# One decoder layer on eight cores: six places for the weight stream, a reordered tail, and decode values in two passes

## The chip, the cores and the metric

The kernel runs on the 8 cores of one Trainium2 chip, each with its own copy of the program and its own inputs. The metric is the device time of the slowest core in microseconds; runs of one kernel are compared by their median. The profile shows one execution on its slowest core, core 0 here; the other cores' records are there too and are used where they differ.

## What is computed

One layer of a decoder, on a prompt of 2048 tokens and on 8 sequences of 4 new tokens. Cut to what matters:

```python
hn = rmsnorm(h, g) ; q, k, v, u, vm = split(hn @ w_in)      # 1024 -> 5 * 512
o_sb  = stick_breaking(q, k, v, bias)   # sigmoids of scores, suffix products over all keys, 8 heads
o_mlp = gelu(u) * (causal_weights @ gelu(vm) + b)           # chunks of 128 tokens
h = h + concat(rmsnorm(o_sb), rmsnorm(o_mlp)) @ w_out
gate, up = rmsnorm(h) @ w_up ; h = h + (gelu(conv3(gate)) * up) @ w_down     # 2816 wide
h = h + sigmoid(rmsnorm(h) @ w_ple_gate) * (p @ w_ple_proj) ; y = rmsnorm(h)
```

The new keys, the values `v` and `vm` of the new tokens and the last convolution rows are outputs as well.

## The kernel before

Each core owns 256 prompt tokens and one decode sequence. With two halo rows, two rows for convolution state and the four decode tokens that makes N = 264 columns (`DEC0:N` are the decode tokens). Features lie on partitions. Weights come in chunks of 512 KB, numbered: K0..3, V 4..7, Q 8..11, U 12..15, VM 16..19, then OUT, UP, PROJ, DOWN, GATE. Every product is made of three matmuls (`split`, L612): ScalarE (ACT) rounds a tensor to a high part, VectorE (DVE) takes the rest as a low part, and TensorE (PE) adds high x high, low x high and high x low.

The program has five stretches.

1. **Own projections**, to about 98 us: K, V, Q, U, VM for the own 264 columns. For V and VM the tokens are the stationary operand and 512 weight columns move; the decode tokens are a stationary operand of 4 columns. K and V weights stay in SBUF. Q, U and VM chunks pass through four places (`s_land`, `stream_at`), chunk n in place n % 4; the SyncE queue (SP), which issues all weight and x loads in program order, waits before U chunk c until Q chunk c is used, and before VM chunk c until U chunk c is used (`load_w`, L371). The stores of k and v go out on the same queue between U and VM.
2. **64 units**, n = 0..63: 8 key tiles (j = n // 8) by 8 heads (head = n % 8). In a unit PE makes the scores of head n, half of the projection of the next tile's keys or values, the transposes `turns(n-2)` of the weighted products (L796), the other half of the projection, and in every second unit the sums with the values (L811). ACT makes two sigmoids (`rest`, `beta`), DVE a scan over `rest`, GpSimd (POOL) the product `beta` (`weigh`, L542). The transposed block leaves bank 3 by ACT in even units and by DVE in odd ones (`turn_out`). Spread over a tile's units: the squares of the tile after next (`square_rows`, ACT L1104, on rows that SP loads once the values two tiles back are made), their inverse root on POOL (`root_of`, L499 to L506) and its row on PE (`root_row`, L640). In unit 9 ACT takes a square root for the MLP group's norm (`om`), whose bank 7 the halo transposes (L827) need next.
3. **The last tile** (units 56 to 63): nothing is left to project; PE makes the MLP half of the output projection instead (`mlp_half`), then `sb_half` for the attention half.
4. **Output norm, then the ConvFFN**: h is made block by block, PE follows with gate 0, up 0, gate 1, ...; `sum_h` and a matmul with `mean` (L1026) give the next norm.
5. **Down, gate of the embedding, final norm.**

Order within an engine is the order in the code; waits are semaphores. `OUT_BANK`, `PROJ_BANK` and `bank[j % 4]`, `bank[4 + j % 3]` give the PSUM banks of stretches 3 to 5.

Of the kernel before, what the change touches and what calls it, by code (L numbers as in the profile page):

```python
# [15 lines left out]
P = 128  # L16
# [33 lines left out]
EXTRA = 2  # L50

# [11 lines left out]
def f32(ap):  # L63
    return ap.bitcast(F32)


def build_program():
# [76 lines left out]
    rs_cols = small("rs_cols", [P, GROUPS])  # L144
    rs = small("rs", [P, N])
# [23 lines left out]
    stream_at = [r_p, r_p + 2 * KB, r_ks + 2 * KB, r_u]  # L169
# [6 lines left out]

    x_row = {g: at(f"x_row{g}", o, [P, DM]) for g, o in ((0, r_t), (1, r_a), (EXTRA, r_o + 1024), (3, r_f), (4, r_a))}
# [62 lines left out]
    def sems(names):  # L240
# [3 lines left out]
    s_landed = [sem(f"s_landed{n}") for n in range(4)]  # L244
# [6 lines left out]
    filled, page_index, far_made, minus_made, few_q_set, few_set = sems("filled page_index far_made minus_made few_q_set few_set")  # L251
# [3 lines left out]
    k_ready, k_out, v_ready, v_out, v_dec_ready, v_dec_done = sems("k_ready k_out v_ready v_out v_dec_ready v_dec_done")  # L255
    q_ready, q_used, q_out, q_hi_done, q_lo_done, u_ready, u_used, u_out, u_done, vm_ready, vm_used, vm_done = sems(
        "q_ready q_used q_out q_hi_done q_lo_done u_ready u_used u_out u_done vm_ready vm_used vm_done")
    ws_masked, mixed_ready, mixed_biased, om_done, om_squared, om_summed, om_inv, om_scaled = sems(
        "ws_masked mixed_ready mixed_biased om_done om_squared om_summed om_inv om_scaled")
# [49 lines left out]

    def own_loads(n):  # L310
        return sum(m % 4 == n % 4 for m in range(Q0, n + 1))
# [24 lines left out]
    def split_of(n):  # L336
        if n < Q0:
            return w_hi[n], w_lo[n]
        if n < OUT0:
            return s_hi[n % 4], s_lo[n % 4]  # L340
        return b_hi[(n - OUT0) % RING], b_lo[(n - OUT0) % RING]

    def land_of(n):
        if n < Q0:
            return w_land[n]
        if n < OUT0:
            return s_land[n % 4]
# [20 lines left out]
    with ctx, nc.Block() as block:  # L368

        @block.sync  # L370
        def _(sp):  # L371
            def load_w(n):
                if n < Q0:
                    sp.dma_start(land_of(n)[:, :], weights[n]).then_inc(w_landed[n], 16)
                elif n < OUT0:
                    if U0 <= n < VM0:
                        sp.wait_ge(*((q_used, n - U0 + 1) if n < U0 + 3 else (q_ready, 4)))
                    elif n >= VM0:
                        sp.wait_ge(*((u_used, n - VM0 + 1) if n < VM0 + 3 else ready("u3")))
                    sp.dma_start(land_of(n)[:, :], weights[n]).then_inc(s_landed[n % 4], 16)  # L380
# [5 lines left out]
            def load_rows(g):  # L386
# [3 lines left out]
                rows = DEC + HALO + STATE if g == EXTRA else P  # L390
# [24 lines left out]
            load_w(U0)  # L415
            load_rows(3)
            load_rows(4)
            for c in range(1, 4):
                load_w(U0 + c)
# [5 lines left out]
            sp.wait_ge(v_dec_done, 1)  # L425
# [4 lines left out]
            sp.wait_ge(vm_used, 1)  # L430
# [43 lines left out]
        def _(pool):  # L474
# [4 lines left out]
            nc.gpsimd.iota(lane[:, :], [[0, PAGES]], base=0, channel_multiplier=1).then_inc(page_index, 1)  # L479
# [1415 lines left out]
```

## Time and profile before

| | |
|---|---|
| runs | 680.97 us median of 3 (679.53, 680.97, 730.69) |
| the profiled execution | 678.34 us; span of core 0: 676.8 us |
| spans of the other cores | 670.2 to 675.9 us |
| PE / DVE / ACT / POOL busy | 93 / 67 / 53 / 36 % of the span |
| mean granted TensorE clock | 0.978 on core 0, 0.975 to 0.991 on the others (1.0 is 2.4 GHz, 0.5 is 1.2 GHz) |
| DMA | 85.37 MB, 126 GB/s mean |

TensorE is busy in nearly all of the span, so what counts are its waits, the matmuls that it is given and its clock. A busy share is a mean over five stretches that differ.

### The profile page before, as it was taken

The page shows a single profiled execution, that of the slowest core. Times are in us where ns is not written, and L with a number is a line of the kernel's source. Part 1 is how long each engine was busy: PE and PEld are TensorE (multiplying, and loading weights), DVE is VectorE, ACT ScalarE, POOL GpSimd, SP SyncE. Part 2 cuts the span into 40 slices and gives each one's busy share as a digit, 9 for nine tenths or more (in the row PEclk, how much of TensorE's full clock was granted, in tenths as well). Part 3 has the DMA queues.
Part 4 walks back from the last instruction along what each step waited for, and adds up shares of the span by engine and source line. Part 5 has one row for each costly group of instructions (what it writes and reads, how often), then busy time and mean ns, then how long its engine had stood idle before and what let it go on. Part 6 is the DMA issues. An engine that isn't in the chain of part 4 may idle for free.

```text
span 676.8 us, 14534 instructions; the slowest of 8 cores (670.2 to 676.8 us)
## 1 busy us (share of the span) xinstructions
PE 629.8 (93%) x4709; PEld 558.3 (82%) x4709; DVE 453.2 (67%) x707; ACT 359.8 (53%) x580; POOL 244.8 (36%) x401
## 2 busy tenths in 40 slices
PE   3999799989999989999999888799999999999983
PEld 3889579788787968878788777699999999999983
DVE  3557406858757676685847985599988888455564
ACT  4747335556464553646437652547655557434342
POOL 0101003536538467466724442415544443000001
PEclk9999799989999998999999999899999999999998
DMA  8929502041412515115133300646555655555301
GB/s 216 319 85 219 195 9 88 2 156 47 141 37 79 168 33 187 32 35 184 37 124 125 142 1 2 248 156 178 177 179 185 187 184 175 178 184 186 98 1 64
DMA packets 31168, 85.37 MB, mean 126 GB/s; under 512 B 3944, under 2 KB 12008, under 8 KB 30968
## 3 DMA queue, kind: packets, MB, share of 16 engines
q1 hardware_dynamic: 28536, 76.06, 35.8%
q0 software_dynamic: 2560, 8.39, 4.2%
q8 instruction: 41, 0.67, 0.4%
q14 instruction: 31, 0.25, 0.1%
HBM read 82.24 MB, written 2.20 MB: 125 GB/s over the span
## 4 chain that ended last, share of the span: by engine, by line
PE 78%; DVE 7%; issue 4%; DMA 4%; POOL 3%; ACT 2%; SPq 1%; DVEq 0%; ACTq 0%; POOLq 0%
PE bank L613 21%; PE bank L614 20%; PE bank L615 20%; PE bank L811 4%; PE bank L796 3%; PE bank L750 3%; PE bank L751 2%; DVE rest L1494 2%; DMA s_land<-weights 2%; DVE b_lo L1385 1%; DMA x_row<-x_rows 1%; DMA x_land<-x_own 1%; POOL pages L546 1%; POOL beta L542 1%; PE bank L640 1%
## 5 line engine op out<-in xcount | busy, mean ns | idle before, releaser
L1494 DVE TENSOR_TENSOR_SCAN rest<-rest 128x256 f32<-128x256 f32 x128 | 90.7, 749 | 49.8 <-ACT rest L1191 47.2
L613 PE MATMUL bank<-hn_hi,b_hi 128*128 128x264 f32 x416 | 120.6, 290 | 3.4 <-DVE hn_lo L1653 1.6
L542 POOL TENSOR_TENSOR beta<-beta,rest 128x512 f32<-128x512 f32 x64 | 75.2, 1175 | 130.4 <-DVE rest L1494 129.6
L615 PE MATMUL bank<-hn_hi,b_lo 128*128 128x264 f32 x416 | 119.1, 286 | 0.0
L614 PE MATMUL bank<-hn_lo,b_hi 128*128 128x264 f32 x416 | 119.0, 286 | 0.0
L1385 DVE TENSOR_TENSOR b_lo<-b_land,b_hi 128x1024 fp32r<-128x1024 f32 x84 | 102.8, 1243 | 13.6 <-ACT b_hi L1093 13.6
L1191 ACT ACTIVATE rest<-bank,minus_bias 128x512 f32<-128x512 f32 x64 | 44.0, 688 | 90.7 <-PE bank L751 74.2
L613 PE MATMUL bank<-x_hi,w_hi 128*128 128x256 f32 (+1 forms) x256 | 76.3, 298 | 11.8 <-DVE w_lo L1379 11.8
L1093 ACT ACTIVATE b_hi<-b_land 128x1024 fp32r<-128x1024 f32 x84 | 83.9, 1046 | 0.0
L613 PEld LDWEIGHTS bank<-hn_hi,b_hi 128*128 128x128 f32 x416 | 79.4, 191 | 5.2 <-issue 5.1
L614 PEld LDWEIGHTS bank<-hn_lo,b_hi 128*128 128x128 f32 x416 | 79.6, 191 | 0.1
L615 PEld LDWEIGHTS bank<-hn_hi,b_lo 128*128 128x128 f32 x416 | 79.2, 190 | 0.0
L614 PE MATMUL bank<-x_lo,w_hi 128*128 128x256 f32 (+1 forms) x256 | 73.4, 287 | 0.0
L615 PE MATMUL bank<-x_hi,w_lo 128*128 128x256 f32 (+1 forms) x256 | 73.3, 286 | 0.0
L613 PEld LDWEIGHTS bank<-x_hi,w_hi 128*128 128x128 f32 x256 | 49.9, 195 | 11.8 <-issue 11.8
L613 PE MATMUL bank<-w_hi,x_hi 128*128 128x512 f32 x136 | 56.5, 416 | 0.0
L615 PE MATMUL bank<-w_hi,x_lo 128*128 128x512 f32 x136 | 53.7, 395 | 0.0
L614 PE MATMUL bank<-w_lo,x_hi 128*128 128x512 f32 x136 | 53.6, 394 | 0.0
L614 PE MATMUL bank<-f_lo,b_hi 128*128 128x262 f32 x176 | 50.0, 284 | 0.0
L613 PE MATMUL bank<-f_hi,b_hi 128*128 128x262 f32 x176 | 49.9, 283 | 0.0
L614 PEld LDWEIGHTS bank<-x_lo,w_hi 128*128 128x128 f32 x256 | 49.8, 195 | 0.0
L615 PE MATMUL bank<-f_hi,b_lo 128*128 128x262 f32 x176 | 49.8, 283 | 0.0
(246 smaller groups left out, 1531.9 us busy)
## 6 DMA issues: line engine op xcount, KB each, us to landing
b_land<-weights SPq DMA_DIRECT2D x84, 512.0 KB, 4.6
x_row<-x_rows SPq DMA_DIRECT2D x16, 512.0 KB, 6.7
x_land<-x_tiles SPq DMA_DIRECT2D x7, 1024.0 KB, 5.7
s_land<-weights SPq DMA_DIRECT2D x12, 512.0 KB, 9.9
w_land<-weights SPq DMA_DIRECT2D x7, 512.0 KB, 10.9
x_land<-x_own SPq DMA_DIRECT2D x4, 264.0 KB, 8.8
x_res<-x_own SPq DMA_DIRECT2D x1, 1056.0 KB, 5.1
y_out<-y_sb SPq DMA_DIRECT2D x1, 528.0 KB, 2.7
```

Source lines behind the costliest of these rows:

```text
L542: nc.gpsimd.tensor_tensor(beta[n % 3][:, :, :], beta[n % 3][:, :, :], rest[n % 3][:, :, 1:TILE + 1], ALU.mult).then_inc(weighed, 1)
L613: nc.tensor.matmul(out, stat_hi, mov_hi, start=first, stop=False)
L614: nc.tensor.matmul(out, stat_hi, mov_lo, start=False, stop=False)
L615: return nc.tensor.matmul(out, stat_lo, mov_hi, start=False, stop=last)
L750: nc.tensor.matmul(out, q_hi[:, p, e, tokens], held, start=True, stop=False)
L751: last = nc.tensor.matmul(out, q_lo[:, p, e, tokens], held, start=False, stop=j > 0)
L796: last = nc.tensor.transpose(bank[3][:, kb * TILE + i * P:kb * TILE + (i + 1) * P], beta[n % 3][:, i, kb * P:(kb + 1) * P], ident[:, :])
L811: last = nc.tensor.matmul(bank[4][HD * e:HD * e + HD, 0:TILE], v[j % 2][:, kb, (2 * p + e) * HD:(2 * p + e + 1) * HD], aT[(2 * q + e) % 3] ...
L1093: nc.scalar.activation(split_of(n)[0][:, :], land_of(n)[:, :], ACT.Copy).then_inc(b_hi_done, 1)
L1191: nc.scalar.activation(rest[n % 3][:, :, 0:TILE], z, ACT.Sigmoid, bias=minus_bias[:, head:head + 1], scale=-1.0).then_inc(rest_out, 1)
L1385: nc.vector.tensor_tensor(lo[:, :], land_of(n)[:, :], f32(hi[:, :]), ALU.subtract).then_inc(b_lo_done, 1)
L1494: nc.vector.tensor_tensor_scan(back, back, back, rest[n % 3][:, i, TILE:TILE + 1], ALU.mult, ALU.min).then_inc(scanned, 1)
```

## The change

Places and loads: six places for Q, U and VM instead of four, so that U0 and U1 need no used chunk. The rows of x that give the norm are loaded in a slightly other order. The first x piece is issued first; ACT runs a one-column copy before it waits for data. Decode values (V and VM): the 4 high columns, 28 columns of zeros and the 4 low columns form one stationary operand `x_dec` of 36 columns. Per k, one matmul of it with the high weights and one of the 4 high columns with the low weights replace three; rows 32 to 35 of the bank then hold low x high, which ACT copies out and DVE adds (`add_decode`). For V these 16 matmuls stand after all of V. Units: `square_rows` moves from heads 1 and 3 to heads 0 and 2, `high_x`/`low_x` and half of `low_keys` move by a head, `root_of` stands before `weigh`. Last tile: `mlp_half` stands before `turns`, all eight `turn_out`s are ACT's, `sb_half`s are reordered around the last `turns`, the eighth uses bank 7. ConvFFN: gate 0 and up 0 are interleaved over k, with new bank numbers.

```diff
-    stream_at = [r_p, r_p + 2 * KB, r_ks + 2 * KB, r_u]
+    stream_at = [r_p, r_p + 2 * KB, r_ks + 2 * KB, r_u, r_q, r_q + 2 * KB]
+    x_dec = small("x_dec", [P, KD, 32 + DEC], F32R)
...
+    STREAM = (4, 5, 0, 1, 2, 3, 0, 1, 2, 3, 0, 1)
+    def slot_of(n):
+        return STREAM[n - Q0]
+    def q_or_u_used(n):
+        if n < U0:
+            return (q_used, n - Q0 + 1) if n < U0 - 1 else (q_ready, 4)
+        return (u_used, n - U0 + 1) if n < VM0 - 1 else ready("u3")
...
-    OUT_BANK = (5, 6, 0, 1, 2, 3, 4, 5)
-    PROJ_BANK = [7] + [(JF - 4 + mt) % 4 for mt in range(4)]
+    OUT_BANK = (5, 6, 0, 1, 2, 3, 4, 7)
+    MAIN, UP = (5, 6, 2, 3), (0, 1, 4)
+    def turned_out(n):
+        last_tile = UNITS - HEADS
+        if n >= last_tile:
+            return turned_out_act, last_tile // 2 + n - last_tile + 1
+        return (turned_out_dve if n % 2 else turned_out_act), n // 2 + 1
...
-                    if U0 <= n < VM0:
-                        sp.wait_ge(*((q_used, n - U0 + 1) if n < U0 + 3 else (q_ready, 4)))
-                    elif n >= VM0:
-                        sp.wait_ge(*((u_used, n - VM0 + 1) if n < VM0 + 3 else ready("u3")))
+                    earlier = [m for m in range(Q0, n) if slot_of(m) == slot_of(n)]
+                    if earlier:
+                        sp.wait_ge(*q_or_u_used(earlier[-1]))
...
+            sp.dma_start(x_land[0][:, 0:2, :], x_own[:, 0:2, :]).then_inc(x_own_landed[0], 16)
             sp.dma_start(cols[:, :], columns).then_inc(cols_loaded, 16)
             sp.dma_start(w_land[0][:, 0:BANK], weights[0, :, 0:BANK]).then_inc(k0_landed, 16)
-            sp.dma_start(x_land[0][:, 0:2, :], x_own[:, 0:2, :]).then_inc(x_own_landed[0], 16)
...
+                if n % 8 in (4, 5) and n // 8 + 2 < TILES:
+                    root_of(n // 8 + 2, n % 8 - 4)
                 weigh(n)
...
+            def decode_rows(out, n, k):
+                hi, lo = rows_of(n, k % 2)
+                if k == 0:
+                    nc.tensor.matmul(out[0:32 + DEC, :], x_dec[:, k, :], hi, start=True, stop=False)
+                last = nc.tensor.matmul(out[0:DEC, :], x_dec[:, k, 0:DEC], lo, start=False, stop=False)
+                if k > 0:
+                    last = nc.tensor.matmul(out[0:32 + DEC, :], x_dec[:, k, :], hi, start=False, stop=k == KD - 1)
+                return last
...
-                    last = split(bank[4][0:DEC, :], *x_of(0, k, DEC0, N), *rows_of(V0 + c, kk), k == 0, k == KD - 1)
+            pe.wait_ge(x_dec_made, 3)
+            for k in range(KD):
+                last = decode_rows(bank[4], V0 + k // 2, k)
...
+                elif n < UNITS:
+                    mlp_half(head)
+                if 2 <= n < UNITS:
                     turns(n - 2)
                 if n < UNITS - HEADS:
                     project(j + 1, head, 1)
-                elif n < UNITS:
-                    mlp_half(head)
...
                 if n == UNITS:
+                    turns(n - 2)
+                    sb_half(4, (0,))
                     sb_half(0, (0,))
                     sb_half(1, (0,))
                 if n == UNITS + 1:
-                    sb_half(0, (1,))
-                    sb_half(1, (1,))
-                    for mt in range(2, 5):
-                        sb_half(mt, (0, 1))
+                    sb_half(2, (0, 1))
+                    for mt in (4, 0, 1):
+                        sb_half(mt, (1,))
+                    turns(n - 2)
+                    sb_half(3, (0, 1))
...
+            for k in range(KD):
+                pe.wait_ge(hn_lo_done, k + 1)
+                for side, out, freed in ((0, bank[MAIN[0]], block_in(MAIN[0])), (1, bank[UP[0]], block_in(UP[0]))):
+                    last = split(out[:, 0:N], *block_of(UP0 + side, k), hn_hi[:, k, :], hn_lo[:, k, :], k == 0, k == KD - 1)
...
+            act.wait_ge(filled, 1)
+            nc.scalar.activation(scratch[:, :], half_power[:, 0:1], ACT.Copy)
             act.wait_ge(cols_loaded, 16)
...
+                if g == 3:
+                    nc.scalar.activation(vm_dec[:, :], bank[3][32:32 + DEC, :], ACT.Copy, scale=rs_cols[32:32 + DEC, EXTRA:EXTRA + 1]).then_inc(dec_low_out, 1)
...
-                if n >= 2 and n % 2 == 0:
+                if n >= 2 and (n % 2 == 0 or n - 2 >= UNITS - HEADS):
                     turn_out(n - 2)
...
-                    if head == 1:
-                        square_rows(groups_of(j + 2)[0])
-                    if head in (2, 3):
-                        high_x(j + 2, head - 2)
-                    if head == 3:
-                        square_rows(groups_of(j + 2)[0] + 1)
+                    if head in (0, 2):
+                        square_rows(groups_of(j + 2)[0] + head // 2)
+                    if head in (2, 4):
+                        high_x(j + 2, head // 2 - 1)
...
+            def add_decode(rows, out, count):
+                dve.wait_ge(dec_low_out, count)
+                nc.vector.scalar_tensor_tensor(rows[:, :], out[0:DEC, :], rs_cols[0:DEC, EXTRA:EXTRA + 1], rows[:, :], ALU.mult, ALU.add).then_inc(dec_added, 1)
```

On SP, after the first x tile is issued, stand before (`s_land_105`..`108` are the four places; `x_row` are rows for the norm):

```order
L414 DMA x_land_114<-x_tiles 128x8x256
L380 DMA s_land_105<-weights 128x1024
L391 DMA x_row_118<-x_rows 128x1024
L391 DMA x_row_119<-x_rows 128x1024
L380 DMA s_land_106<-weights 128x1024
L380 DMA s_land_107<-weights 128x1024
L380 DMA s_land_108<-weights 128x1024
L421 DMA k_out<-kT 512x1x256
```

and now (`s_land_112` and `_113` are the third and fourth place, which no Q chunk used):

```order
L440 DMA x_land_121<-x_tiles 128x8x256
L417 DMA x_row_126<-x_rows 128x1024
L406 DMA s_land_112<-weights 128x1024
L406 DMA s_land_113<-weights 128x1024
L417 DMA x_row_127<-x_rows 128x1024
L406 DMA s_land_110<-weights 128x1024
L406 DMA s_land_111<-weights 128x1024
L448 DMA k_out<-kT 512x1x256
```

U0 and U1 stand ahead of every wait for a used chunk; U2 and U3 keep their waits and stand right before the stores, as before.

On ACT, in units 8 and 9, stand before (`rest`, `beta` are a unit's sigmoids, `x_row` the square, `rs` the root of unit 9):

```order
L1191 ACTIVATE rest_150<-bank,minus_bias 128x2x256
L1194 ACTIVATE beta_153<-bank,consts_sb 128x512
L1200 ACTIVATE aT_154<-bank 128x512
L1191 ACTIVATE rest_148<-bank,minus_bias 128x2x256
L1194 ACTIVATE beta_151<-bank,consts_sb 128x512
L1104 ACTIVATE x_row_122,square_sum<-x_row_122 128x1024
L1265 ACTIVATE rs<-bank,eps 128x264
```

and now:

```order
L1248 ACTIVATE rest_158<-bank,minus_bias 128x2x256
L1251 ACTIVATE beta_161<-bank,consts_sb 128x512
L1257 ACTIVATE aT_162<-bank 128x512
L1155 ACTIVATE x_row_130,square_sum<-x_row_130 128x1024
L1248 ACTIVATE rest_156<-bank,minus_bias 128x2x256
L1251 ACTIVATE beta_159<-bank,consts_sb 128x512
L1320 ACTIVATE rs<-bank,eps 128x264
```

The square, and its wait for a load, moved ahead of unit 9's sigmoids.

On PE, in unit 62 of the last tile, stand before (L750/L751 are scores, L796 the transposes of unit 60, `mlp_hi` the MLP half):

```order
L750 MATMUL bank0<-keys1_143,q_hi_140 128x256
L751 MATMUL bank0<-keys1_143,q_lo_141 128x256
L796 MATMUL bank3<-ident_sb_43,beta0_151 128x128 x4
L613 MATMUL bank5<-mlp_hi_195,b_hi6_171 128x264
L614 MATMUL bank5<-mlp_lo_196,b_hi6_171 128x264
```

and now the end of the twelve matmuls of the MLP half, and what follows:

```order
L637 MATMUL bank5<-mlp_hi_203,b_hi6_179 128x264
L638 MATMUL bank5<-mlp_lo_204,b_hi6_179 128x264
L639 MATMUL bank5<-mlp_hi_203,b_lo6_189 128x264
L836 MATMUL bank3<-ident_sb_43,beta0_159 128x128 x4
L851 MATMUL bank4<-aT1_163,v1_153 64x256
```

The twelve matmuls now stand between the scores and the transposes.

## Rows read from the trace of the kernel before

**Rows 1.** Waits of TensorE, whole span: total us, times, longest.

```profile
PE bank L613 <- DVE w_lo L1379: 11.8, 1, 11.8
PE bank L796 <- DVE aT L1500: 6.0, 5, 2.0
PE bank L613 <- DVE s_lo L1379: 5.0, 2, 4.1
PE bank L640 <- POOL rs_cols L506: 3.8, 3, 2.2
PE bank L827 <- ACT rs L1265: 2.1, 1, 2.1
```

**Rows 2.** Windows, TensorE, core 0: us, busy (count), granted clock, DMA share, GB/s.

```profile
66.00:80.00 14.00, 9.94 (x43) 0.76 0.60 208
...
250.00:300.00 50.00, 47.75 (x332) 0.97 0.25 82
...
450.00:637.00 187.00, 187.00 (x1546) 1.00 0.58 179
```

**Rows 3.** Timeline, ScalarE, start: start us, us, what, [idle before].

```profile
8.25 1.28 ACT L1133 ACT_TABLE_LOAD   x1 [8.25 <-DMA x_land<-x_own]
...
10.10 1.32 ACT L1088 ACTIVATE w_hi<-w_land,cols 128x512 fp32r<-128x512 f32 x2
```

**Rows 4.** Timeline, VectorE: low part of K chunk 1.

```profile
14.21 1.41 DVE L1379 SCALAR_TENSOR_TENSOR w_lo<-w_land,cols,w_hi 128x512 fp32r<-128x512 f32 x2 [1.13 <-ACT w_hi L1088]
```

**Rows 5.** Timeline, TensorE: V stage, its root row, first matmul of Q.

```profile
26.70 0.40 PE L613 MATMUL bank<-w_hi,x_hi 128*4 128x512 f32 x1
...
27.40 0.40 PE L613 MATMUL bank<-w_hi,x_hi 128*128 128x512 f32 x1
...
37.88 0.61 PE L640 MATMUL bank<-ident_sb,rs_cols 128*128 128x128 f32 x4
...
43.47 0.28 PE L613 MATMUL bank<-x_hi,s_hi 128*128 128x264 f32 x1
```

**Rows 6.** Timeline, GpSimd: the first root is ready.

```profile
32.38 0.20 POOL L506 TENSOR_TENSOR rs_cols<-guess,guess_sq 128x3 f32<-128x3 f32 x1
```

**Rows 7.** Timeline, SP queue: U1 to U3, then VM0 to VM3 issued.

```profile
49.56 6.25 SPq L380 DMA_DIRECT2D s_land<-weights  x3
...
59.80 8.92 SPq L380 DMA_DIRECT2D s_land<-weights  x4
```

**Rows 8.** Timeline, ScalarE: high part of VM0.

```profile
70.44 1.33 ACT L1088 ACTIVATE s_hi<-s_land,cols 128x512 fp32r<-128x512 f32 x2 [4.53 <-DMA s_land<-weights]
```

**Rows 9.** Timeline, TensorE: first matmul of VM, core 0, then core 7.

```profile
72.37 0.77 PE L613 MATMUL bank<-s_hi,x_hi 128*128 128x512 f32 x1 [4.06 <-DVE s_lo L1379]
...
72.01 0.47 PE L613 MATMUL bank<-s_hi,x_hi 128*128 128x512 f32 x1 [3.11 <-DVE s_lo L1379]
```

**Rows 10.** Timeline, ScalarE, unit 9, and the square of unit 25.

```profile
142.46 0.69 ACT L1191 ACTIVATE rest<-bank,minus_bias 128x512 f32<-128x512 f32 x1 [2.96 <-PE bank L751]
...
144.52 1.06 ACT L1104 ACTIVATE x_row<-x_row 128x1024 f32<-128x1024 f32 x1 [0.79 <-DMA x_row<-x_rows]
...
227.72 1.06 ACT L1104 ACTIVATE x_row<-x_row 128x1024 f32<-128x1024 f32 x1 [2.34 <-DMA x_row<-x_rows]
```

**Rows 11.** Timeline, TensorE: halo transposes of unit 9.

```profile
147.72 0.41 PE L827 MATMUL bank<-ident_sb,halo_b 128*128 128x128 f32 x2 [2.11 <-ACT rs L1265]
```

**Rows 12.** Timelines, unit 25: GpSimd's product, TensorE's transposes of it.

```profile
226.57 1.09 POOL L542 TENSOR_TENSOR beta<-beta,rest 128x512 f32<-128x512 f32 x1 [1.65 <-DVE rest L1494]
...
234.76 0.60 PE L796 MATMUL bank<-ident_sb,beta 128*128 128x128 f32 x4
```

**Rows 13.** Windows, all engines, last tile: PE, PEld, DVE, ACT, POOL busy, clock, DMA.

```profile
375.00:414.00 39.00, 31.76 (x240) 27.15 (x240) 35.40 (x53) 22.31 (x36) 18.48 (x27) 0.96 0.17 63
```

**Rows 14.** Timelines: VectorE's sum of squares for the FFN norm, TensorE's matmul of it.

```profile
440.57 4.23 DVE L1657 TENSOR_REDUCE rs<-sq 128x264 f32<-128x2112 f32 x1
...
446.70 0.61 PE L1026 MATMUL bank<-rs,mean 128*128 128x264 f32 x2
```

More of the change, by code:

```diff
@@ L144, in build_program @@
     rs_cols = small("rs_cols", [P, GROUPS])
+    scratch = small("scratch", [P, 1])
     rs = small("rs", [P, N])
@@ L243, in build_program @@
     w_landed = [sem(f"w_landed{n}") for n in range(8)]
-    s_landed = [sem(f"s_landed{n}") for n in range(4)]
+    s_landed = [sem(f"s_landed{n}") for n in range(6)]
     x_own_landed = [sem(f"x_own_landed{n}") for n in range(4)]
@@ L308, in at_slot @@
         return next((name for name, s in slots.items() if s == slot), None)
+    STREAM = (4, 5, 0, 1, 2, 3, 0, 1, 2, 3, 0, 1)
+    def slot_of(n):
+        return STREAM[n - Q0]
     def own_loads(n):
-        return sum(m % 4 == n % 4 for m in range(Q0, n + 1))
+        return sum(slot_of(m) == slot_of(n) for m in range(Q0, n + 1))
+    def q_or_u_used(n):
+        if n < U0:
+            return (q_used, n - Q0 + 1) if n < U0 - 1 else (q_ready, 4)
+        return (u_used, n - U0 + 1) if n < VM0 - 1 else ready("u3")
     def b_landed(n):
@@ L355, in build_program @@
     BIASED = (2, 5, 7, 10)
-    OUT_BANK = (5, 6, 0, 1, 2, 3, 4, 5)
-    PROJ_BANK = [7] + [(JF - 4 + mt) % 4 for mt in range(4)]
+    OUT_BANK = (5, 6, 0, 1, 2, 3, 4, 7)
+    MAIN, UP = (5, 6, 2, 3), (0, 1, 4)
+    PROJ_BANK = [7] + [MAIN[(JF - 4 + mt) % 4] for mt in range(4)]
     PROJ_BANK += PROJ_BANK[0:3]
@@ L414, in _ @@
             sp.dma_start(x_land[1][:, :, 0:TILE], x_tiles[0]).then_inc(x_landed[1], 16)
-            load_w(U0)
             load_rows(3)
+            for c in range(2):
+                load_w(U0 + c)
             load_rows(4)
-            for c in range(1, 4):
+            for c in range(2, 4):
                 load_w(U0 + c)
@@ L576, in _ @@
                     nc.gpsimd.memset(oT[:, :, DEC0 - STATE:DEC0], 0.0).then_inc(state_zeroed, 1)
-                if n % 8 in (4, 5) and n // 8 + 2 < TILES:
-                    root_of(n // 8 + 2, n % 8 - 4)
                 for first, load, page in ((9, key_page, 0), (19, key_page, 8), (28, value_page, 0), (39, value_page, 8)):
@@ L709, in _ @@
                                 pe.wait_ge(x_lo_done, x_pieces(1))
-                        last = split(bank[g][0:b - a, :], *x_of(t, k, a, b), *rows_of(VM0 + c, kk), k == 0, k == KD - 1)
+                        if g == 3:
+                            last = decode_rows(bank[g], VM0 + c, k)
+                        else:
+                            last = split(bank[g], *x_of(t, k, a, b), *rows_of(VM0 + c, kk), k == 0, k == KD - 1)
                         if k == KD - 1:
@@ L1044, in _ @@
                 if mt < 4:
-                    pe.wait_ge(proj_out, max(m for m in range(KD) if PROJ_BANK[m] == mt) + 1)
+                    pe.wait_ge(proj_out, max(m for m in range(KD) if PROJ_BANK[m] == MAIN[mt]) + 1)
                 else:
@@ L1435, in _ @@
                 keys_out(0, mt)
-            for c in range(4):
-                low_in(Q0 + c)
+            low_in(Q0)
+            low_in(Q0 + 1)
+            add_decode(v_dec, bank[4], 1)
+            low_in(Q0 + 2)
+            low_in(Q0 + 3)
             low_keys(0, slice(0, 2))
@@ L1471, in _ @@
             root_row_out(1)
+            add_decode(vm_dec, bank[3], 2)
             def merge_chunk(c):
@@ L1601, in _ @@
                     scan(n)
-                if n >= 2 and n % 2 == 1:
+                if n % 2 == 1 and 0 <= n - 2 < UNITS - HEADS:
                     turn_out(n - 2)
```

132 lines of the change are left out of this document (69 added, 63 removed).

## Prediction, made before the changed kernel ran

> **What bounds the kernel now.** I first read the busy share of each engine, then TensorE's waits, then the windows with the granted clock, and last the timelines around each wait. TensorE is busy in 93% of the span; in the ConvFFN from 450 to 637 us it is busy in all 187.0 of 187.0 us [rows 2]. Nothing is gained there, but nothing is lost on the way either: a microsecond saved ahead of it reaches the end. What TensorE waits for is a short list [rows 1]: the first weights (11.8 us), five waits in the last tile for VectorE's copies of transposed blocks (6.0), two for stream weights (5.0), three for a root from GpSimd (3.8), one for ScalarE's root in unit 9 (2.1). The list is nearly the same on all cores. Beside the waits stands the clock: after the 4.1 us wait for VM's weights [rows 9] the window 66 to 80 us has a mean clock of 0.76 on core 0 [rows 2], while core 7, after a wait of 3.11 us, ran on at full clock: its first matmul took 0.47 us, core 0's 0.77 [rows 9]. So the sum is one of waits removed, matmuls removed and clock regained, read on core 0, the slowest.
>
> **The change part by part.** All against the profiled execution, 678.34 us.
>
> *Start.* The first x piece lands at 8.25 us, then a table load of 1.28 us begins [rows 3]; x's high part ends at 10.10 when the weights' begins, so 1.85 us lie between landing and the weights' rounding. The added one-column copy takes the table load ahead of the data, and x issued first takes x's own rounding ahead of the weights' landing. The same bytes are due by 8.25 us in either order, so the first weight piece bounds the start: 1.85 us gained. But K chunk 1 keeps its landing: its low part is made from 14.21 us, the first half by about 15.0 [rows 4], while TensorE, 1.85 us earlier, would want it at about 14.5. I keep 1.4.
>
> *V decode.* The 4-column matmuls go at the pace of the others: from 26.70 to 27.40 are three of them, 0.233 us each [rows 5]. For 36 columns, between the 4 and the 128 that both take 0.40 us, I take the same. 24 become 16: 8 x 0.233 = 1.9 us. Now a wait appears. The V matmuls before the root row shrink by 6 x 3 x 0.233 = 4.2 us, since all decode matmuls stand last; so TensorE would come to the root row at 37.88 - 4.2 - 1.4 = 32.3 us, and GpSimd has the root at 32.58 [rows 6], with the load of the decode rows larger than before about 33.0. That is a wait of 0.7. Start and V together: 1.4 + 1.9 - 0.7 = 2.6; Q starts at 40.9 instead of 43.47 [rows 5]. The three x_dec operations lie on VectorE between V and Q weights, and add_decode ahead of the low parts of Q2 and Q3, due 5 us later: nothing.
>
> *Six places.* U0 and U1 land long before use. But TensorE stands at VM0, not at U0, and VM0's chunk goes into the third place, which U0 occupies: it is issued when U0 is used, as before, right behind the stores of k and v on the same queue. It was issued at 59.80 and its rounding began at 70.44 [rows 7, 8], 10.6 us later. What changes is the backlog: U1 to U3 were issued from 49.56 on [rows 7], together with two x rows; now only U2 and U3 are left there. At the 208 GB/s of 66 to 80 us [rows 2] a 512 KB chunk takes 2.5 us, and not quite one of them is the backlog that goes. I take 2.0 us off the 5.0; below lies 0 (stores alone set it), above 5.0 (wait gone). With 3.0 us left the wait is as long as core 7's, which kept its clock; core 0 lost 0.24 x 14 = 3.4 us of clock, about 0.8 of it while standing. Half of the rest: 1.3. Sum 3.3.
>
> By the Trainium skill, "DMA: Bandwidth & Descriptors", section "Queues, rings and completion order", each DMA engine consumes one queue's descriptors in ring order. By that rule more places cannot lift VM0 over stores issued earlier, only a shorter backlog can, and the whole part would be worth 0 to 2 us; if loads went past the stores it would be the full 5.0 and the clock. The 10.6 us above fit the rule.
>
> *VM decode.* Again 8 matmuls fewer: 1.9 us. ScalarE's copy, VectorE's add and the gelu follow in a row, some 1.5 us more before the first sigmoids; TensorE has scores, projections and mixing until unit 2. Nothing.
>
> *Units: squares at heads 0 and 2.* The square of unit 9 began at 144.52, when its rows landed [rows 10]. Now it stands in unit 8, ahead of unit 9's sigmoids, which began at 142.46. So ScalarE squares at the same time, then makes those sigmoids (1.3 us), and only then the root for which TensorE waited 2.11 us before L827 [rows 11]. That wait grows by 1.4 us, a loss. In the other tiles the same stall delays head 1's sigmoids. The longest is in unit 25: they ended 2.34 us before 227.72, took 1.27 and so began at 224.11; behind the square they would begin at 228.96, 4.8 us later [rows 10]. GpSimd finished unit 25's product at 227.66, and TensorE took it at 234.76 [rows 12]: 7.1 us of cover. Hidden, but if the cover were gone each tile would pay.
>
> *Units: root_of ahead of weigh, second square a head earlier.* GpSimd makes the root in the time in which it waited for VectorE's scan. The three waits for it, 3.8 us, go [rows 1]. After the longest of them, 2.2 us, the clock fell (0.97 over 50 us: 1.5 [rows 2]); I count 1.3. Sum 5.1.
>
> *Last tile.* VectorE is busy 35.4 of 39 us, TensorE 31.8, ScalarE 22.3 [rows 13]. Four copies of 0.6 us leave VectorE, and twelve matmuls (about 1.5 us) stand between scores and transposes, so the copy has time to be made. TensorE idles 7.2 us there. All engines then need about 6 us per pair of units against TensorE's 6.0: I leave 2.7 us of waits and take 4.5, and 1.3 of the clock's 0.04 x 39 = 1.6. Bounds: 2.4 (what VectorE is relieved of) and 8.8.
>
> *Gate 0 and up 0 interleaved.* Six matmuls per block of h where three were, while h comes at VectorE's pace. But the matmul of the sum at 446.70 needs VectorE's sum, done at 444.80, and VectorE's order is unchanged [rows 14]; behind that sum the low part for up 1 is made, by about 445.9, and up 1 began before about 0.4 us behind 446.70. So the sum's matmul can gain 1.9 us and what follows it 1.2, which I take.
>
> Sum: 2.6 + 3.3 + 1.9 - 1.4 + 5.1 + 5.8 + 1.2 = 18.5 us. 678.3 - 18.5 = 659.8. The undisturbed runs of before stand 1.2 and 2.6 us above the profiled one, so I forecast **661 us**.
>
> **The rivals.** Measurements of this kernel can tell about 2% from no change; 2% below 680.97 is 667.4.
>
> A. *The squares cost more than unit 9.* ScalarE stands through most of each tile's first unit; if TensorE then waits about 1.5 us in each of the five tiles, 7.5 us go back: 668.5. For it: the rows land 2 to 4 us after head 1's sigmoids began [rows 10]; against it: the 7.1 us of cover.
>
> B. *The six places do nothing.* The stores set VM0's landing, and the start is bound by chunk 1's landing fully: 3.3 and 0.7 go: 665.
>
> C. *The last tile only changes its bound.* ScalarE gets the copies, its own rounding and sigmoids, and each pair stays at the pace of the slowest engine: 2.4 gained instead of 5.8, so 664.4.
>
> D. *Fewer waits keep the clock up everywhere.* All the dips on core 0 vanish, and more of the VM wait: 5 to 7 us more, 655.
>
> E. *Slower.* One mechanism: the stall of ScalarE at head 0 passes its cover (once sigmoids are later than 7 us), TensorE stands over 3 us in each of tiles 3 to 7, and after such a wait runs for some microseconds at half the clock, as at 72 us. Each tile then costs 3 + 2.5 us or more, 27 us in all: 688. It decides from about 3.7 us per tile on. Little speaks for it, since the delay is bounded by the landing at 4.8 us.
>
> **How the numbers follow.** Forecast 0.52, with a range of its own of 656 to 666 (the tail 2 us either way, the VM wait 2 us either way, the clock 1 to 2). A 0.15, B 0.12, C 0.10, D 0.07, E 0.04. Eight in ten reach from D to A: 654 to 669. Faster by over 2% is nearly all of the forecast, of C and of D, most of B, a third of A: 0.78. Slower is E: 0.04. Within 2%: 0.18.
>
> **What would show each step right or wrong.** The first matmul at about 10.0 us and Q at about 41; a wait of some 0.7 us at the first root row. At VM0 one wait of about 3 us, with a clock dip or without; if it is 5, B holds. At the halo transposes of unit 9 a wait of 3.5 us, not 2.1. No waits for the root of tiles 3 to 5. Waits for copies in the last tile of under 3 us, now from ScalarE; if they are still 5 to 6, C. The sum's matmul waits for VectorE's sum instead of following gate 1 at once. New waits of over 1 us at the transposes in the second or third unit of each tile would be A; with clock dips, E. The prediction falls if TensorE's removed waits come back as waits on another engine in the same stretch.

## The result: slower by 0.7%, and the profile after

The changed kernel takes 686.4 us (median of six runs) against 680.3 us, a ratio of 1.0069 with a 95% interval of 1.0038 to 1.0100. In some runs, two of these six and all of squares_root, start_back and low_stores among them, the cores of one die ran at a lower clock; the medians here take in every run and the ratios leave those runs out, so differences are read from the ratios. The loss is then 4.7 us. Forecast were 661 us: the 19 us of gain did not come, and about 5 us more are lost.

The profiled execution took 686.9 us; its slowest core is core 2 (span 685.3 us), its fastest core 3 (672.8). Before, the cores lay between 670.2 and 676.8 us. So between these two executions the typical core lost about 4 us and the slowest 8.5. TensorE's waits on core 2, over the whole span (total us, times, longest), answer to [rows 1]:

```profile
PE bank L637 <- DVE w_lo L1434: 10.1, 2, 7.7
PE bank L836 <- DVE aT L1569: 8.6, 8, 3.2
PE bank L637 <- DVE s_lo L1434: 6.4, 1, 6.4
PE bank L867 <- ACT rs L1320: 3.8, 1, 3.8
PE bank L867 <- DVE few_scale L1626: 3.6, 1, 3.6
PE bank L637 <- DVE hn_lo L1721: 3.2, 1, 3.2
PE bank L637 <- DVE h L1651: 2.1, 1, 2.1
...
PE bank L1077 <- DVE rs L1725: 1.0, 1, 1.0
```

Three waits of before, below the five of [rows 1] on the same core:

```profile
PE bank L613 <- DVE x_res L1666: 2.1, 1, 2.1
PE bank L613 <- DVE hn_lo L1653: 1.6, 4, 0.8
PE bank L613 <- DVE h L1582: 1.3, 1, 1.3
```

The units' waits for the root of the x rows are gone, as forecast, and so are most waits for copies in the last tile. But the wait for the stream weights (s_lo) is no shorter, the wait for unit 9's root (L867 for rs) has grown, the one for h went from 1.3 to 2.1 us, and the one for hn_lo, the low part that the ConvFFN's first matmuls need, from 1.6 us in four waits to 3.2 in one. New are a wait for a column few_scale and waits for copies (aT) in tiles 3 to 6, the longest in unit 26, behind ScalarE's stall in unit 24:

```profile
228.81 1.06 ACT L1155 ACTIVATE x_row<-x_row 128x1024 f32<-128x1024 f32 x1 [6.93 <-DMA x_row<-x_rows]
...
232.83 0.63 PE L836 MATMUL bank<-ident_sb,beta 128*128 128x128 f32 x4 [3.21 <-DVE aT L1569]
```

Where the time lies is best seen by stage. The table gives the time in us from the first matmul of one stage to that of the next (the first line counts from the start of the span), read from TensorE's timeline on each core, as the median over the eight cores. rows_first and low_stores_2 are two of the experiments below. Tiles are counted from 1, so "tile 5" is units 32 to 39; "rest" the ConvFFN and all behind it; "tail" runs from unit 56 to the first ConvFFN matmul:

```
stage             before   after   rows_first  low_stores_2
start, K           24.3     23.8      24.0        25.0
V                  18.1     17.2      17.1        16.3
Q, U               29.1     28.8      28.9        24.3
VM to unit 0       24.8     23.3      23.2        20.9
tile 1             38.8     38.8      38.8        38.8
tile 2             39.8     40.5      38.2        38.1
tile 3             40.2     41.0      39.5        39.4
tile 4             41.2     41.8      38.7        38.7
tile 5             39.5     44.7      40.8        40.8
tile 6             39.4     40.8      39.4        39.4
tile 7             38.0     38.0      38.0        38.0
tail               54.7     52.8      50.8        48.4
rest              244.2    244.0     244.0       244.0
```

On core 2, tiles 2, 4 and 5 took 43.5, 43.5 and 46.9 us. Here is the start of tile 5 there: the load's issue, then ScalarE, VectorE and TensorE (start us, us, engine and line, what, count, [idle before and its end]).

```profile
263.02 10.39 SPq L417 DMA_DIRECT2D x_row<-x_rows  x2
...
271.86 1.06 ACT L1155 ACTIVATE x_row<-x_row 128x1024 f32<-128x1024 f32 x1 [5.13 <-DMA x_row<-x_rows]
...
272.92 0.67 ACT L1248 ACTIVATE rest<-bank,minus_bias 128x512 f32<-128x512 f32 x1
...
273.76 1.39 DVE L1563 TENSOR_TENSOR_SCAN rest<-rest 128x256 f32<-128x256 f32 x2 [4.28 <-ACT rest L1248]
275.07 0.67 DVE L1569 COPY aT<-bank 128x512 f32<-128x512 f32 x1
275.65 0.15 DVE L1626 COPY few_scale<-bank 128x1 f32<-128x1 f32 x1
...
276.06 0.66 PE L867 MATMUL bank<-ident_sb,halo_b 128*128 128x128 f32 x2 [3.60 <-DVE few_scale L1626]
...
278.00 0.41 PE L637 MATMUL bank<-x_hi,w_hi 128*128 128x256 f32 x1
...
281.95 0.28 PE L637 MATMUL bank<-x_hi,w_hi 128*128 128x256 f32 x1
```

Read it from the top. ScalarE stands 5.13 us for the rows that it squares at head 0 (unit 32). Behind the square it makes unit 33's sigmoids. VectorE idles 4.28 us for these, scans unit 33, and only then makes what stands behind the scan in its own order: the copy aT of unit 31 and few_scale, a copy of 0.15 us that empties bank 7. TensorE needs bank 7 for the halo transposes and stands 3.60 us. After it, a matmul of 256 columns takes 0.41 us instead of 0.28. The granted clock says the same (window, its length, then busy time of TensorE, of its weight loads, of DVE, ACT and GpSimd, then clock, DMA share, GB/s; core 2), also behind the waits for VM0 and for h:

```profile
66.00:80.00 14.00, 8.09 (x25) 5.93 (x26) 6.84 (x12) 6.59 (x12) 0.00 (x0) 0.76 0.54 193
...
270.00:285.00 15.00, 11.40 (x85) 10.37 (x84) 5.28 (x10) 6.54 (x11) 4.76 (x9) 0.77 0.31 97
...
419.00:425.00 6.00, 5.89 (x25) 4.55 (x26) 1.19 (x2) 0.00 (x0) 0.81 (x2) 0.50 0.00 0
```

0.50 is the lower of the clock's two levels, 1.2 of 2.4 GHz.

How long a stall ScalarE can have at head 0 is seen by comparing cores in tile 4. The stall in unit 24 was 6.9 to 7.4 us on cores 1, 2, 4 and 6, and the tile took 43.5 to 44.0 us there; it was 4.7 to 5.0 us on the other four, and the tile took 39.7 to 40.1 us.

### The profile page after: what moved, and what is told of

Its sections match the earlier page's. It is cut to its first block, busy times and chain, and to the rows that moved or that the text cites. A ratio compares the mean times of both kernels' runs of the same rounds, so it can differ in the third digit from the quotient of the medians.

```text
span 685.3 us, 14503 instructions; the slowest of 8 cores (672.8 to 685.3 us)
## 1 busy us (share of the span) xinstructions
PE 630.2 (92%) x4693; PEld 561.1 (82%) x4693; DVE 457.1 (67%) x708; ACT 362.1 (53%) x586; POOL 251.8 (37%) x401
## 4 chain that ended last, share of the span: by engine, by line
PE 72%; DVE 7%; DMA 7%; issue 4%; ACT 4%; POOL 3%; SPq 1%; DVEq 0%; ACTq 0%; POOLq 0%
PE bank L637 19%; PE bank L638 18%; PE bank L639 18%; PE bank L851 4%; DMA x_row<-x_rows 4%; PE bank L836 3%; PE bank L790 2%; DMA s_land<-weights 2%; PE bank L791 2%; DMA w_land<-weights 1%; DVE rest L1563 1%; DVE b_lo L1440 1%; POOL pages L570 1%; ACT b_hi L1144 1%; DVE rs L1729 1%
## 5 line engine op out<-in xcount | busy, mean ns | idle before, releaser
L1563 DVE TENSOR_TENSOR_SCAN rest<-rest 128x256 f32<-128x256 f32 x128 | 98.9, 813 | 53.8 <-ACT rest L1248 48.7
L566 POOL TENSOR_TENSOR beta<-beta,rest 128x512 f32<-128x512 f32 x64 | 77.1, 1205 | 137.0 <-DVE rest L1563 131.0
L637 PE MATMUL bank<-x_hi,w_hi 128*128 128x256 f32 (+1 forms) x256 | 78.3, 306 | 10.1 <-DVE w_lo L1434 10.1
L639 PE MATMUL bank<-x_hi,w_lo 128*128 128x256 f32 (+1 forms) x256 | 75.0, 293 | 0.0
L637 PEld LDWEIGHTS bank<-x_hi,w_hi 128*128 128x128 f32 x256 | 51.6, 201 | 10.4 <-issue 10.4
L637 PE MATMUL bank<-w_hi,x_hi 128*128 128x512 f32 x128 | 53.2, 416 | 0.0
L638 PEld LDWEIGHTS bank<-x_lo,w_hi 128*128 128x128 f32 x256 | 51.6, 202 | 0.0
L639 PEld LDWEIGHTS bank<-x_hi,w_lo 128*128 128x128 f32 x256 | 51.4, 201 | 0.0
L639 PE MATMUL bank<-w_hi,x_lo 128*128 128x512 f32 x128 | 50.5, 395 | 0.0
L638 PE MATMUL bank<-w_lo,x_hi 128*128 128x512 f32 x128 | 50.4, 394 | 0.0
## 6 DMA issues: line engine op xcount, KB each, us to landing
w_land<-weights SPq DMA_DIRECT2D x7, 512.0 KB, 12.5
```

The source lines that it names most:

```text
L566: nc.gpsimd.tensor_tensor(beta[n % 3][:, :, :], beta[n % 3][:, :, :], rest[n % 3][:, :, 1:TILE + 1], ALU.mult).then_inc(weighed, 1)
L637: nc.tensor.matmul(out, stat_hi, mov_hi, start=first, stop=False)
L638: nc.tensor.matmul(out, stat_hi, mov_lo, start=False, stop=False)
L639: return nc.tensor.matmul(out, stat_lo, mov_hi, start=False, stop=last)
L1563: nc.vector.tensor_tensor_scan(back, back, back, rest[n % 3][:, i, TILE:TILE + 1], ALU.mult, ALU.min).then_inc(scanned, 1)
```

## The experiments

Three theories came out of these rows: (1) the landing of the x rows makes ScalarE, and with it VectorE's queue, late; (2) the stores, not the places, set VM0's landing; (3) the tail gives its gain back in one wait for h. Theory 4 is on gate 0 and up 0, theory 5 on the start.

**rows_first**

```
 for t in range(2, TILES):
-    sp.dma_start(x_land[t % 2]..., x_tiles[t - 1])...
     if t > 2:
         load_rows(groups_of(t)[0])
+    sp.dma_start(x_land[t % 2]..., x_tiles[t - 1])...
```

> The changed kernel, with one SyncE load moved: the x rows that ScalarE squares at head 0 of a tile are issued ahead of the 1 MB x tile instead of behind it. Nothing else differs, so the squares still stand at heads 0 and 2. Theory 1 (ScalarE stands for the rows' landing, which makes the sigmoids, VectorE's scan and all that is queued behind the scan late): ScalarE's five stalls of 5.0 to 6.9 us shrink to 3 us or less each, TensorE's wait of 3.0 to 3.6 us at the halo transposes of unit 33 is gone, and so are most of its waits for copies in tiles 3 to 6; 672 to 677 us against 686. Rival (the new order of VectorE's key and x halves costs the time, not the landing): the stalls shrink and the time stays at 684 to 687.

667.7 us; ratio to before 0.9807 (0.9774 to 0.9840). Against the changed kernel (1.0069), one line on SyncE's queue is worth 2.6%, 18 us. On core 1, the slowest, the square of unit 32 (the longest stall at head 0 there is 3.4 us, in unit 40) and TensorE's waits:

```profile
254.66 1.06 ACT L1155 ACTIVATE x_row<-x_row 128x1024 f32<-128x1024 f32 x1 [0.87 <-DMA x_row<-x_rows]
```

```profile
PE bank L637 <- DVE s_lo L1434: 5.4, 1, 5.4
...
PE bank L836 <- DVE aT L1569: 2.7, 5, 1.1
PE bank L637 <- DVE h L1651: 2.1, 1, 2.1
```

The wait for copies fell from 8.6 to 2.7 us. The waits before L867, for few_scale and for the root of unit 9, are gone on all eight cores (core 7 keeps 0.3 us). Theory 1 holds, the rival falls; the time is 4 us below the lower end of what I expected. Part of the 18 us is more than the changed kernel had lost: tile 2 takes 38.2 us here and took 39.8 before.

In tiles 2 to 7 the median core takes 234.6 us here against 247.7 in the changed kernel. Added up from the two traces, TensorE's waits over 0.3 us in these tiles are 2.0 against 12.0 us, and the time lost to the lower clock (half of the time at that level) is 0.0 against 2.6 us. So some 10 us of the 13 are waits, and 2 to 3 the clock behind them; on core 2 of the changed kernel they are 15.3 and 6.8 us.

**squares_back**

```
-if head in (0, 2):
-    square_rows(groups_of(j + 2)[0] + head // 2)
-if head in (2, 4):
-    high_x(j + 2, head // 2 - 1)
+if head == 1:
+    square_rows(groups_of(j + 2)[0])
+if head in (2, 3):
+    high_x(j + 2, head - 2)
+if head == 3:
+    square_rows(groups_of(j + 2)[0] + 1)
```

and low_keys and low_x of VectorE back likewise.

> The changed kernel with squares, x halves and key halves back at the heads of the kernel before; the root stays ahead of weigh, and all other parts stay. Theory 1: tile stages 2 to 6 lose their 9 us and gain the root waits too, so 670 to 676 us. Rival (the squares cost nothing, the loss is the larger spread among cores by the clock): 683 to 687 us. A second rival, that root ahead of weigh delays GpSimd's own work: TensorE waits in tiles 2 to 6 stay.

670.5 us, ratio 0.9850 (0.9812 to 0.9888): the same part undone the other way gives 15 us. Tile 5 takes 39.6 us. The larger spread among cores stayed, 11.5 us between the fastest and the slowest (rows_first: 6.3 us): tile 2 takes 38.4 us on one core and 43.1 on another, with waits for unit 9's root of 1.2 to 3.5 us. ScalarE's stalls did not go either. On core 4, in unit 33:

```profile
265.98 1.06 ACT L1155 ACTIVATE x_row<-x_row 128x1024 f32<-128x1024 f32 x1 [5.13 <-DMA x_row<-x_rows]
```

Tile 5 took 40.3 us on this core, and 40.0 on core 2 of the kernel before with a stall of 4.7 us there. In the changed kernel a stall of 4.3 us one unit earlier (cores 1 and 4) comes with 43.5 us. So it is not the length of the stall alone that costs, but what stands behind it.

**squares_only**: this part alone on the kernel before.

> The kernel before with only the schedule of squares, x halves and key halves changed. Theory 1: ScalarE stands 5 to 7 us at head 0 of five tiles, TensorE gets waits behind VectorE's late scans: 684 to 690 us, with the largest loss in the stage from unit 32 to 40. Rival: 679 to 682 us.

702.8 us, ratio 1.0302 (1.0271 to 1.0333): worse than either theory said. TensorE's waits on its slowest core:

```profile
PE bank L796 <- DVE aT L1498: 11.8, 8, 3.9
...
PE bank L640 <- POOL rs_cols L506: 8.0, 4, 3.4
...
PE bank L827 <- ACT rs L1263: 4.7, 1, 4.7
PE bank L827 <- DVE few_scale L1555: 4.4, 1, 4.4
```

The second row is the surprise: the waits for the root of the x rows, 3.8 us before [rows 1], are 8.0. VectorE and GpSimd in unit 12 and 13, core 0, tell why:

```profile
165.73 2.91 DVE L1417 TENSOR_TENSOR keys<-kT,keys 64x512 fp32r<-64x512 f32 x2
168.67 1.22 DVE L1388 TENSOR_TENSOR x_lo<-x_land,x_hi 128x1024 fp32r<-128x1024 f32 x1
...
170.14 1.39 DVE L1492 TENSOR_TENSOR_SCAN rest<-rest 128x256 f32<-128x256 f32 x2
...
172.91 1.09 POOL L542 TENSOR_TENSOR beta<-beta,rest 128x512 f32<-128x512 f32 x1
...
175.09 0.64 POOL L503 TENSOR_TENSOR guess<-guess,consts_sb 128x2 f32<-128x2 f32 x1
```

Key and x halves now stand together ahead of unit 13's scan, GpSimd's product waits for the scan, and the second half of the root stands behind the product.

**root_only**: root_of ahead of weigh, alone on the kernel before.

```
+if n % 8 in (4, 5) and n // 8 + 2 < TILES:
+    root_of(n // 8 + 2, n % 8 - 4)
 weigh(n)
```

> The kernel before with only GpSimd's root of the next rows moved ahead of weigh. The prediction's term: three waits of 3.8 us in all go, and 1.3 us of clock comes back: 675.5 us. Rival: the waits turn into waits for VectorE's copies and sums in the same units, 679 to 681 us.

675.9 us, ratio 0.9921 (0.9894 to 0.9949), 3.5 to 7.2 us: the term of 5.1 us is right.

**squares_root**, **squares_root_2**: squares_only and root_only together, on the kernel before. The second is the same kernel once more, and the figures are its.

> The kernel before with the squares schedule and with the root ahead of weigh. Squares alone took 22 us and root alone gave 5. Theory 1 says the two are not independent: with the squares late, GpSimd's root behind weigh waits for the late scan too, so TensorE's waits for it grow from 3.8 to 7.6 us. Root ahead then gives about 10 us here, not 5: 692 to 694 us. Rival (they add): 697.5 us.

> The same kernel as squares_root. On the undisturbed die its cores took 675.6 to 684.9 us, those of squares_only 690.2 to 702.0. Theory 1 with interaction: root ahead is worth 10 us or more here, 686 to 693 us. Rival (the two steps add): 697.5 us.

685.9 us, ratio 1.0099 (1.0071 to 1.0128). Beside the squares, root ahead is worth 1.0302 - 1.0099 = 0.0203, 14 us, where alone it is worth 5. The two steps do not add. The waits for the root go (8.0 us), and with them most of the low clock: in tiles 2 to 7 the time lost to it is 3.4 us on the median core, against 10.2 in squares_only.

**four_places**: rows_first with the order of places 0, 1, 2, 3 as before.

```
-STREAM = (4, 5, 0, 1, 2, 3, 0, 1, 2, 3, 0, 1)
+STREAM = (0, 1, 2, 3, 0, 1, 2, 3, 0, 1, 2, 3)
```

> The kernel of the run rows_first, with the stream weights in four places again instead of six; the order of the loads stays. Theory 2: the six places are worth nothing; the wait at VM0 stays at 5 to 6.5 us: 667 to 668.5 us. The prediction's own term (2.0 us of wait and 1.3 us of clock): 671 us.

666.6 us, ratio 0.9823 (0.9793 to 0.9853), against 0.9807: a difference of 1 us, within the intervals. From Q to unit 0 it is 52.2 us against 51.9. The six places are worth nothing that can be measured.

**stores_behind**: rows_first with the stores later.

```
+for c in range(4):
+    load_w(VM0 + c)
 sp.wait_ge(k_out, 4)
 ...                          # the four stores of K and V
-for c in range(4):
-    load_w(VM0 + c)
```

> The kernel of the run rows_first, with the stores of K and V issued behind the four VM weight loads instead of ahead of them. Theory 2 (the 1 MB of stores ahead of VM0 on SyncE's queue sets its landing; the places do not): VM0 lands 4 to 5 us after its issue instead of 11, TensorE's wait of 5.6 us at VM0 goes to under 1 us, and the dip of the clock behind it goes too: 661 to 663 us against 667.7. Rival (VM0 waits for the use of U0, or the queue is slow by itself): the wait stays at 5 us, 667 us.

660.2 us, ratio 0.9727 (0.9699 to 0.9755), 1 us below the range expected. First rows_first, then stores_behind, both core 1: SyncE's queue, ScalarE's high part of VM0, and the window with the granted clock.

```profile
53.92 0.62 SPq L448 DMA_DIRECT2D k_out<-kT  x1
...
57.26 8.20 SPq L406 DMA_DIRECT2D s_land<-weights  x4
...
68.55 2.61 ACT L1139 ACTIVATE s_hi<-s_land,cols 128x512 fp32r<-128x512 f32 x4 [6.68 <-DMA s_land<-weights]
...
66.00:80.00 14.00, 9.51 (x30) 7.04 (x31) 6.83 (x12) 6.58 (x12) 0.00 (x0) 0.76 0.46 173
```

```profile
50.48 14.88 SPq L406 DMA_DIRECT2D s_land<-weights  x6
65.45 0.62 SPq L450 DMA_DIRECT2D k_out<-kT  x1
...
61.18 1.34 ACT L1139 ACTIVATE s_hi<-s_land,cols 128x512 fp32r<-128x512 f32 x2
...
66.00:80.00 14.00, 14.00 (x63) 10.54 (x63) 5.98 (x12) 3.98 (x8) 0.00 (x0) 1.00 0.73 151
```

VM0 was issued at 57.26 and rounded 11.3 us later. Now it is issued at 56.32, the third of the six, and has landed when ScalarE comes to it 4.9 us later. TensorE's wait is 0.9 us, and the clock stays up. From Q to VM 4.6 us went, from VM to unit 0 another 2.3 (the clock): 6.9 us by stage, 5.4 us by the ratios of the two (0.9807 - 0.9727). By the Trainium skill, "DMA: Bandwidth & Descriptors", section "Queues, rings and completion order", each DMA engine consumes the descriptors of one ring in order; both runs agree with it (11.3 and at most 4.9 us), though stores and loads sharing the bandwidth would look alike.

**low_behind**: rows_first, VectorE.

```
-if n in (62, 63):
-    low(UP0 + n - 62)
+if n in (64, 65):
+    low(UP0 + n - 64)
```

> The kernel of the run rows_first, with VectorE's low parts of the first two ConvFFN chunks two units later, behind the last addition to h and the low part of the block that TensorE wants. Theory 3 (what the last tile gained is given back by a wait of 1.3 to 2.1 us for h, because VectorE makes the 1.2 us low part first, and by the clock behind that wait): the wait is under 0.5 us, the stage from unit 56 to the norm takes 48 to 49 us on all cores instead of 50.0 to 53.4; 664 to 665.5 us. Rival (the last tile is bound by another engine): the wait moves to ScalarE's or VectorE's copies and the time stays at 667 to 668 us.

663.8 us, ratio 0.9760 (0.9728 to 0.9792). In the changed kernel, core 2, the low part stands ahead of the addition that TensorE waits for; here, core 2 as well, it stands behind:

```profile
417.33 1.19 DVE L1440 TENSOR_TENSOR b_lo<-b_land,b_hi 128x1024 fp32r<-128x1024 f32 x1
418.45 0.41 DVE L1651 TENSOR_TENSOR h<-x_res,bank 128x264 f32<-128x264 f32 x1
...
419.11 0.56 PE L637 MATMUL bank<-sb_hi,b_hi 128*128 128x264 f32 x1 [2.14 <-DVE h L1651]
```

```profile
397.36 0.41 DVE L1651 TENSOR_TENSOR h<-x_res,bank 128x264 f32<-128x264 f32 x1
397.83 1.20 DVE L1643 SCALAR_TENSOR_TENSOR sb_lo<-oT,cols,sb_hi 128x264 fp32r<-128x264 f32 x1
398.95 1.21 DVE L1440 TENSOR_TENSOR b_lo<-b_land,b_hi 128x1024 fp32r<-128x1024 f32 x1
```

The wait for h is gone, the time is 3.2 us below that of rows_first by the ratios, and the tail takes 48.4 us as the median over the cores. With the wait it took 50.0 us on core 4 of the changed kernel and 52.2 to 53.5 on the other seven.

**gate_first**: rows_first with all of gate 0 ahead of up 0.

> The kernel of the run rows_first, with the matmuls of gate 0 and up 0 one after the other again instead of interleaved. The prediction's term says 1.2 us slower, 669 us. Theory 4 (VectorE's reductions behind the blocks of h set the time, and the matmuls only fill it): within 0.3 us, 667.7 us.

666.8 us, ratio 0.9813 (0.9788 to 0.9838), against 0.9807. The intervals alone would leave room for the 1.2 us forecast; but behind the first ConvFFN matmul it takes 244.1 us against 244.0. Interleaving gives nothing that can be seen.

**start_back**, **start_back_2** (the same kernel once more, whose figures are given): rows_first without the one-column copy, and with cols and the first weights issued ahead of the first x piece.

> The kernel of the run rows_first with the start as before: no one-column copy ahead, and the first x piece issued third. Theory 5 (the first 30 us are bound by the data that has to land, so an earlier first matmul only waits longer for the second K chunk): the first matmul 2.3 us later, the K stage shorter by 2 us or more, 667 to 667.8 us. The prediction's term says 1.4 us slower: 669 us.

> The same kernel as start_back. On the undisturbed die its cores took 659.3 to 663.9 us, those of rows_first 659.9 to 662.2. Theory 5 (the landing of the data bounds the first 30 us): 666 to 668 us. The prediction's term: 669 us.

667.0 us, ratio 0.9825 (0.9799 to 0.9851), not distinguishable from 0.9807. The first matmul is 2.1 us later, but start and K together take 24.2 us against 24.0, and Q starts no later (at 41.1 us against 41.2, medians over the cores): the new start only waits longer for the second K chunk.

**low_stores**, **low_stores_2** (the same kernel once more, whose figures are given): rows_first with both repairs, stores_behind and low_behind.

> The kernel of the run rows_first with both repairs: the stores of K and V behind the VM loads, and VectorE's two low parts behind the last addition to h. The two waits stand in different stages, so if Theories 2 and 3 are right the gains add: 667.5 less 7 less 3.5, so 656 to 658 us. Rival (DMA or clock moved by one repair undoes the other): 659 to 661 us.

> The same kernel as low_stores, for its time beside undisturbed runs. On the undisturbed die of that run its cores took 651.6 to 655.9 us: with Theories 2 and 3, 655 to 658 us for the slowest core. Rival: 659 to 661 us.

656.2 us, ratio 0.9669 (0.9649 to 0.9689): 3.3% faster than the kernel before and 4.0% faster than the changed one (0.9669 / 1.0069 = 0.960). The page's first line, and TensorE's waits on the slowest core:

```profile
span 654.1 us, 14503 instructions; the slowest of 8 cores (650.5 to 654.1 us)
```

```profile
PE bank L637 <- DVE hn_lo L1721: 3.2, 1, 3.2
PE bank L836 <- DVE aT L1569: 2.5, 4, 1.1
...
PE bank L637 <- DVE s_lo L1434: 0.9, 1, 0.9
```

## Why the prediction was wrong, step by step

**Squares at heads 0 and 2: the step that failed.** It was put at 1.4 us of loss in unit 9 and "hidden" elsewhere, under 7.1 us of cover [rows 10, 12]. Undoing it, or its wait, gives 15 to 18 us. Three things in it were wrong. First, the stall was taken as 4.8 us at most, from the landing on core 0 of the kernel before, where the rows are issued behind 1 MB of x tile too; it was 5.0 to 6.9 us on core 2, and 3.5 to 7.4 over all cores. Second, the cover was measured on one consumer, the transposes of unit 25's own product. What ran out was the cover of other work behind the late scan in VectorE's order: the copy of few_scale (0.15 us) and the copies aT. Third, the clock behind the longer waits. Rival A had the place and the sign but 7.5 us; the waits that the prediction named for it, over 1 us at the transposes of a tile's third unit, are there (1.5, 3.2 and 1.2 us in units 18, 26 and 42, core 2). Rival E, with a chance of 0.04, had the mechanism (waits of over 3 us, and half the clock behind them), though not VectorE's queue as the way. That its 688 us lie near the result is luck: it takes 27 us off a gain of 18.5, where 15 to 18 were taken off half that gain.

**root_of ahead of weigh: right**, 5.1 us forecast, 5.4 measured alone (0.9921). But it was taken as independent of the step above; beside the squares it is worth 14 us. In the changed kernel it hides part of their loss.

**Unit 9's root**: a wait of 3.5 us was forecast; core 2 shows 3.8, core 0 1.9.

**V and VM decode: right in kind, and near in size.** V with the root's wait was put at 1.2 us and measured 1.0; the wait was put at 0.7 and is 1.2 on core 0. On a core without that wait (core 2) V takes 16.3 us instead of 18.1, the 1.9 forecast. VM was put at 1.9 and measured 1.5. The 1.3 us of clock that was to come back behind VM0's wait did not: from Q to unit 0 the median core lost 3.4 us to it before and after.

**Start: mis-sized**, 1.4 us forecast, nothing measured. The first matmul came at 7.7 us on core 2, not at the 10.0 forecast, and then TensorE stood 2.3 us for the second chunk. The landing of K chunk 1 was named as the bound, and then not followed to its end.

**Six places: mis-sized**, 3.3 us forecast, nothing measured; rival B was right. The backlog of U chunks is not what VM0 waited for. The stores are: 5 us by the ratios, 7 by stage lie there.

**Last tile and gate 0 with up 0**: 7.0 us forecast, 1.9 measured (54.7 to 52.8, tail). The waits for copies did go, from 6.0 to about 1.9 us, and the 2.1 us for x_res too. But TensorE came earlier to h, which VectorE makes behind a low part, waited 2.1 us on seven of eight cores where it had waited 1.3, and ran at half the clock for a while behind it; and at the first ConvFFN matmul it waits 3.2 us for VectorE's hn_lo instead of 0.8. This wait stands in every kernel with the new tail, low_stores_2 too, and no run tried to shorten it. The prediction had said that it falls if removed waits come back in the same stretch; it looked for them on another engine, and they came back on VectorE itself. The forecast said that the sum's matmul would wait for VectorE's sum; it does (1.0 us at L1077), and the interleaving gained nothing.

Put together from the measured sizes: 1.0 + 1.5 + 5.4 + 1.9 = 9.8 us gained and 15 to 18 lost, so 5 to 8 us slower, against 4.7 measured. That is a check on the order of size only, since two of the steps do not add.

**Still open.** rows_first and its successors keep a wait of 1.1 us in unit 32 that squares_back does not have (tile 5: 40.8 against 39.6 us). VectorE's new order of key and x halves is the likely cause; it was not tried alone. Nor was the work behind the scan moved (few_scale or the copies ahead of it): that VectorE's order carries the delay is read from the timeline of tile 5, while both experiments take away the stall or its place.

## What to carry to other kernels

When an engine is made to stand earlier, list everything that is queued behind the work it delays, on the next engine too, and take the shortest cover among them, not that of the one consumer in mind. Look at what stands ahead of a load on its own queue: a megabyte tile ahead of the rows cost 18 us, a megabyte of stores ahead of weights 5 to 7, and each was one line to move. And steps that share an engine are to be priced together, since one can cover or uncover the other.

## What the chip showed that was not expected

A difference of 0.8 us in a wait for h came with 2.3 to 3.6 us. Seven cores of the changed kernel stood 2.1 us before h, and took 18.9 to 20.2 us from unit 63 to the matmul of the mean; core 4 stood 1.3 us and took 16.6. In rows_first three cores stood 2.1 us and took 18.9 to 20.0, and five stood 1.3 us, of which four took 16.6 or 16.7 and one 18.1. Behind VM's wait of 0.9 us (stores_behind) the clock stayed at 1.00. The cores of the changed kernel lie 12.5 us apart instead of 6.6, and the slowest of eight sets the time; tiles 2, 4 and 5 make up 8.7 of the 12.5 us between the slowest core and the fastest. Why the same program waits 1.3 us on one core and 2.1 on another was not found.

Also, with the stores of K and V under way the loads moved slowly. On core 0 of rows_first, 55 to 70 us, the DMA engines are as busy in the first two windows as in the third, but move half to two thirds as much (the last three columns: granted clock, DMA share, GB/s):

```profile
55.00:60.00 5.00, 5.00 (x44) 5.00 (x43) 3.91 (x6) 4.75 (x6) 1.38 (x6) 1.00 1.16 215
60.00:65.00 5.00, 4.00 (x34) 3.79 (x32) 3.57 (x7) 0.30 (x1) 0.00 (x0) 1.00 1.04 171
65.00:70.00 5.00, 0.39 (x1) 0.42 (x2) 1.50 (x3) 2.32 (x4) 0.00 (x0) 0.70 1.01 347
```

That the stores are the reason is read from when they were issued (52.87 to 56.1 us on this core); no run measured them alone.
